# Which experts are read in converted form, how block 8 is routed, and who does the first copies and last statistics, in an eight-core decoder trunk

### Which function is being tuned?

```python
def reference(x, w_in, b_in, ..., w_router, router_bias, w_gate, w_up, w_down, ln2_g, ln2_b):
    for l in range(DEPTH):                                   # DEPTH = 2
        mix = hybrid_mixer(x, w_in[l], ...)                  # 1024 -> 2048, gMLP half and conv half, -> 1024
        x = layer_norm(DEEPNORM_ALPHA * x + mix, ln1_g[l], ln1_b[l])
        ffn = grouped_moe(x, w_router, router_bias, w_gate[l], w_up[l], w_down[l])
        x = layer_norm(DEEPNORM_ALPHA * x + ffn, ln2_g[l], ln2_b[l])
    return x

def grouped_moe(x, w_router, router_bias, w_gate, w_up, w_down):   # 16 experts, 1024 -> 512 -> 1024, top 2
    scores = softmax(t @ w_router)
    ...  # best group of 4 by the sum of its top-2, then the top-2 experts in it; gates renormalised
    h = silu(t @ w_gate[e]) * (t @ w_up[e])
    out = sum_e combine[:, e] * (h @ w_down[e])
```

### Which lines change?

Four things change. (1) `STAGED` names experts 4, 5, 7, 8, 10, 11, 13, 14 of the walk in place of 0, 1, 2, 3, 6, 8, 10, 12, still eight of them, and every converted unit is read by a SyncE DMA (before: only units 0 to 10, the others by GpSimd). (2) Routing runs in groups (0), (1,2), (3,4,5), (6,7), (8) in place of (0), (1,2), (3,4,5), (6,7,8). (3) At the start the first two weight loads no longer wait for the small parameter loads, the transposed-input copies of blocks 0 and 1 go to ACT, and some of layer 0's parameter preparation and the last diagonal matrix go to POOL. (4) In the last layer norm, tiles with even numbers get mean and variance by two ACT passes with an accumulated output, and all tiles multiply by gamma on DVE, where the program before could choose POOL.

```diff
--- before.py
+++ after.py
@@ -330,7 +330,7 @@
 NB = 256
 NU = 16
 NPRE = 11
-STAGED = (0, 1, 2, 3, 6, 8, 10, 12)
+STAGED = (4, 5, 7, 8, 10, 11, 13, 14)
 UNIT = 8192
 ORDER = tuple((q % 4) * 4 + q // 4 for q in range(16))
 NJ = CAP // 128
@@ -501,6 +501,11 @@
             return S.add("act", lambda e: e.activation(out=out, in_=in_, func=func, **kw),
                          reads=[in_, bias, scale], writes=[out], dur=d)
 
+        def acc(out, in_, func, bias, accum):
+            kw = {} if bias is None else {"bias": bias}
+            return S.add("act", lambda e: e.activation(out=out, in_=in_, func=func, accum_out=accum, **kw),
+                         reads=[in_, bias], writes=[out, accum], dur=0.34 + ncols(out) / 1000.0)
+
         def vdur(eng, out, two):
             n = ncols(out)
             if eng == "pool":
@@ -675,13 +680,14 @@
             cp("dve", P["Ch"][:, :, :], pb)
             banks.put(bk, T1())
             yield
+            be = "pool" if l == 0 else "dve"
             for half in range(2):
                 for r in (0, 32, 64):
                     rf = rowf[:, half * 768:half * 768 + 768]
-                    cp("dve", rt[:, :], rf)
+                    cp(be, rt[:, :], rf)
                     cp("dve", P["brow"][r:r + 1, half * 768:(half + 1) * 768], rt[r:r + 1, :])
                     if r < 64:
-                        tt("dve", rf, rf, rt[:, :], ALU.subtract)
+                        tt(be, rf, rf, rt[:, :], ALU.subtract)
                     yield
             done(("params", l))
             l1_load(l)
@@ -704,13 +710,13 @@
                        after=after, nbytes=2 << 20)
 
         def weights_thread(l):
-            if l == 0:
-                yield (lambda: 0.0 if "early" in F else None)
             for (u, src) in ((0, w_in_d[l, 3]), (1, w_in_d[l, 2]), (2, w_in_d[l, 0]), (3, w_in_d[l, 1]),
                              (9, w_out_d[l, 0]), (10, w_out_d[l, 1])):
                 if l > 0:
                     yield W(("un", l - 1, u))
-                load_unit(u, src, F["early"] if l == 0 else ())
+                if l == 0 and u == 2:
+                    yield (lambda: 0.0 if "early" in F else None)
+                load_unit(u, src, F["early"] if l == 0 and u > 1 else ())
                 F[("w", l, u)] = T1()
                 yield 0.0
 
@@ -736,7 +742,7 @@
             for cc in range(4):
                 for (k0, k1) in ((0, 16), (16, CW)):
                     nk = k1 - k0
-                    tt("dve", Dk[cc][:, k0:k1, :], cmat[:, :].unsqueeze(1).to_broadcast([128, nk, 128]),
+                    tt("pool" if l == 0 and cc == 3 else "dve", Dk[cc][:, k0:k1, :], cmat[:, :].unsqueeze(1).to_broadcast([128, nk, 128]),
                        cw3[:, k0:k1, cc].unsqueeze(2).to_broadcast([128, nk, 128]), ALU.mult)
                     yield
                 done(("dk", l, cc))
@@ -760,16 +766,28 @@
                 bounds_check=bound[0], oob_is_err=False), reads=[idx, in_], writes=[], dma=True, extra_deps=after,
                 dur=1.1, nbytes=nbytes)
 
-
-        def ln_tile(xt, g_bc, b_bc, eps, split=False):
+        junk_t = [None]
+
+
+        def ln_tile(xt, g_bc, b_bc, eps, split=False, tail=0):
             q = yield from lnq.get()
             st, mv, r = q
-            for c in range(2):
-                bn_stats(st[:, 6 * c:6 * c + 6], xt[:, c * 512:(c + 1) * 512])
-            yield
-            bn_aggr(mv[:, :], st[:, :])
-            yield
-            tsc("dve", mv[:, 1:2], mv[:, 1:2], eps, None, ALU.add)
+            if tail == 2:
+                acc(junk_t[0], xt, AF.Identity, None, mv[:, 0:1])
+                yield
+                tsc("dve", mv[:, 0:1], mv[:, 0:1], 1.0 / D, None, ALU.mult)
+                tsc("dve", st[:, 0:1], mv[:, 0:1], -1.0, None, ALU.mult)
+                yield
+                acc(junk_t[0], xt, AF.Square, st[:, 0:1], mv[:, 1:2])
+                yield
+                tsc("dve", mv[:, 1:2], mv[:, 1:2], 1.0 / D, eps, ALU.mult, ALU.add)
+            else:
+                for c in range(2):
+                    bn_stats(st[:, 6 * c:6 * c + 6], xt[:, c * 512:(c + 1) * 512])
+                yield
+                bn_aggr(mv[:, :], st[:, :])
+                yield
+                tsc("dve", mv[:, 1:2], mv[:, 1:2], eps, None, ALU.add)
             yield
             poolpow(r[:, 0:1], mv[:, 1:2], 1)
             yield
@@ -787,7 +805,7 @@
             act(xt, xt, AF.Identity, bias=r[:, 1:2], scale=r[:, 0:1])
             lnq.put(q, T1())
             yield
-            tt("pool" if S.free["pool"] + 1.4 < S.free["dve"] else "dve", xt, xt, g_bc, ALU.mult)
+            tt("pool" if S.free["pool"] + 1.4 < S.free["dve"] and not tail else "dve", xt, xt, g_bc, ALU.mult)
             yield
             tt("dve", xt, xt, b_bc, ALU.add)
             yield
@@ -947,7 +965,8 @@
                     tr(pt[:, k, :], xc[:, k * 128:(k + 1) * 128], identb[:, :])
                 xciR.put(xc, T1())
                 yield
-                any_cp(xTb[bi % 2][:, :, j * 128:(j + 1) * 128], pt)
+                (cp("act", xTb[bi % 2][:, :, j * 128:(j + 1) * 128], pt) if l == 0 and bi < 2 else
+                 any_cp(xTb[bi % 2][:, :, j * 128:(j + 1) * 128], pt))
                 banks.put(bk, T1())
                 done(("xT", l, bi, j))
                 if bi not in full:
@@ -1243,7 +1262,7 @@
             def r_thread():
                 if l == 0:
                     yield W("fills")
-                for bs in ((0,), (1, 2), (3, 4, 5), (6, 7, 8)):
+                for bs in ((0,), (1, 2), (3, 4, 5), (6, 7), (8,)):
                     if bs[0] not in full:
                         continue
                     tiles = [(b2, j) for b2 in bs for j in range(blocks[b2][1])]
@@ -1300,7 +1319,7 @@
                     if u // 3 in STAGED:
                         yield (lambda u=u: RUN.now if u in staged[l] else None)
                         src, op = staged[l][u]
-                        dma("sp" if u < 11 else "pool", units[u % NU], src, after=[op] + first_rows(u), nbytes=1 << 20)
+                        dma("sp", units[u % NU], src, after=[op] + first_rows(u), nbytes=1 << 20)
                     else:
                         load_unit(u % NU, usrc(l, u), first_rows(u))
                     G[("u", u)] = T1()
@@ -1539,6 +1558,7 @@
         def final(l):
             A.reset()
             tiles = [A.alloc((128, D), F32) for _ in range(16)]
+            junk_t[0] = A.alloc((128, D), F32)
 
             def tile(bi, j, i):
                 xt = tiles[i - 1]
@@ -1547,7 +1567,10 @@
                 dma("sp" if j == 0 else "act", xt, x1d[i * 128:(i + 1) * 128, :],
                     after=[d for g in range(4) for d in y_adds[l][g][-NJ:]], nbytes=1 << 19)
                 yield
-                yield from ln_tile(xt, l2g_bc, l2b_bc, EPS / ALPHA ** 2)
+                if i % 2:
+                    yield from ln_tile(xt, l2g_bc, l2b_bc, EPS / ALPHA ** 2, tail=1)
+                else:
+                    yield from ln_tile(xt, l2g_bc, l2b_bc, EPS / ALPHA ** 2, tail=2)
                 out_dmas.append(dma("sp", out_d[(i - 1) * 128:i * 128, :], xt, nbytes=1 << 19))
 
             for bi in range(1, nblk):
```

### What does the profiler show before the change?

One profiled execution on the slowest core, in us unless ns is written; L12 is line 12 of the kernel. 1 busy time (PEld: TensorE's weight loads), 2 busy tenths in 40 slices (PEclk: granted clock), 3 DMA queues, 4 the chain that ended last, 5 costly groups with the idle time before them and its releaser, 6 DMA issues.

```text
span 1949.2 us, 29617 instructions; the slowest of 8 cores (1882.5 to 1949.2 us)
## 1 busy us (share of the span) xinstructions
PE 1416.7 (73%) x9662; PEld 960.0 (49%) x9662; DVE 940.7 (48%) x1958; ACT 634.9 (33%) x890; POOL 692.7 (36%) x828
## 2 busy tenths in 40 slices
PE   2998797797717787776849978997851688877910
PEld 1776675675514444444437756665631345444500
DVE  6557476466641232221557777776542122222257
ACT  0444345252302232222335544453320222222322
POOL 1332134225124343532334336335104344444346
PEclk9877798998758898987979979989865899988965
DMA  8465877953427999999644767774532999997483
GB/s 149 107 103 76 163 88 123 154 92 127 157 66 143 207 229 200 210 175 192 113 120 66 128 143 97 147 158 60 194 125 52 189 221 223 215 172 155 77 246 140
DMA packets 65142, 282.80 MB, mean 145 GB/s; under 512 B 17501, under 2 KB 19029, under 8 KB 49612
## 3 DMA queue, kind: packets, MB, share of 16 engines
q0 software_dynamic: 38304, 191.37, 57.0%
q1 hardware_dynamic: 24382, 84.33, 12.8%
q10 hardware_dynamic: 2286, 5.02, 0.7%
HBM read 333.82 MB, written 135.17 MB: 241 GB/s over the span
## 4 chain that ended last, share of the span: by engine, by line
PE 41%; DMA 27%; DVE 11%; issue 11%; POOL 3%; ACT 3%; ACTq 1%; another core or an unknown queue 1%; DVEq 1%; POOLq 0%; SPq 0%
PE ps L478 36%; DMA arena<-x1b,tcol 17%; PE ps L484 5%; DVE arena L523 3%; DMA arena<-x 3%; DMA arena<-x1d 2%; ACT arena L501 2%; DMA x1d<-arena,tcol 2%; DMA x1d<-arena 2%; DVE arena L519 2%; DVE lnst L551 1%; DVE rsc L523 1%; ACTq L226 1%; DVE arena L515 1%
## 5 line engine op out<-in xcount | busy, mean ns | idle before, releaser
L478 PE MATMUL ps<-arena 128*128 128x256 bf16 (+4 forms) x7412 | 1194.2, 321 | 85.7 <-ACT arena L501 23.5
L478 PEld LDWEIGHTS ps<-arena 128*128 128x128 bf16 x7412 | 733.1, 102 | 489.7 <-issue 174.8
L501 ACT ACTIVATE arena<-ps 128x384 f32<-128x384 f32 (+2 forms) x289 | 192.2, 673 | 504.8 <-PE ps L478 264.4
L752 POOL DMA_INDIRECT x1d<-arena,tcol x96 | 154.1, 1606 | 321.8 <-DVE arena L513 142.7
L484 PE MATMUL ps<-identb,arena 128*128 128x128 bf16 x1040 | 95.1, 261 | 197.2 <-DMA arena<-x1b,tcol 136.8
L523 DVE TENSOR_TENSOR arena<-arena,ps 128x384 bf16<-128x384 f32 x128 | 70.8, 554 | 298.8 <-PE ps L478 276.7
L484 PEld LDWEIGHTS ps<-identb,arena 128*128 128x128 bf16 x1040 | 83.4, 119 | 213.7 <-issue 209.9
L501 ACT ACTIVATE arena<-ps,pcol 128x256 bf16<-128x256 f32 (+4 forms) x208 | 88.3, 460 | 196.2 <-PE ps L478 172.3
L523 DVE TENSOR_TENSOR arena<-arena,lnp 128x1024 f32<-128x1024 f32 (+1 forms) x108 | 138.5, 1292 | 27.9 <-ACT arena L501 22.6
L501 ACT ACT_TABLE_LOAD x75 | 96.2, 1283 | 162.8 <-issue 91.5
L529 DVE COPY arena<-ps 128x1024 bf16<-128x1024 bf16 (+1 forms) x68 | 46.7, 689 | 202.9 <-PE ps L484 202.7
(11 more groups left out here) (121 smaller groups left out, 1049.1 us busy)
## 6 DMA issues: line engine op xcount, KB each, us to landing
arena<-wst POOLq DMA_DIRECT2D x26, 1024.0 KB
arena<-wst SPq DMA_DIRECT2D x22, 1024.0 KB, 7.6
x1d<-arena SPq DMA_DIRECT2D x33, 512.0 KB, 8.2
wst<-w_gate POOLq DMA_DIRECT2D x16, 1024.0 KB
wst<-w_up POOLq DMA_DIRECT2D x16, 1024.0 KB
wst<-w_down POOLq DMA_DIRECT2D x16, 1024.0 KB
arena<-w_gate POOLq DMA_DIRECT2D x16, 1024.0 KB
arena<-w_up POOLq DMA_DIRECT2D x16, 1024.0 KB
```

What stands on the lines that cost most here:

```text
L478: return S.add("pe", lambda e: e.matmul(out, lhsT, rhs, start=start, stop=stop), reads=[lhsT, rhs], writes=[out], dur=d)
L501: return S.add("act", lambda e: e.activation(out=out, in_=in_, func=func, **kw), reads=[in_, bias, scale], writes=[out], dur=d)
L752: return S.add("pool", lambda e: e.indirect_dma_start(out=dst, out_offset=bass.IndirectOffsetOnAxis(ap=idx, axis=0), in_=in_, in_offset=No ...
```

### What were the times without the change?

| | value |
|---|---|
| time, median of 3 runs | 1952.06 us (1946.85 to 1973.56) |
| profiled execution, its time / span of slowest core (core 7) | 1950.81 us / 1949.2 us |
| spans of the 8 cores | 1882.5 to 1949.2 us |
| PE / DVE / ACT / POOL busy share | 73% / 48% / 33% / 36% |
| software queue: bytes, share of 16 DMA engines | 191.37 MB, 57.0% |
| hardware queue q1: bytes, share | 84.33 MB, 12.8% |
| chain that ended last, gathered rows (`arena<-x1b,tcol`) | 17% of the span |
| last 95 us: 32 `bn_stats` on DVE | 21.8 us, 686 ns each |
| last 95 us: 21 / 11 layer-norm multiplies and adds on DVE / POOL | 1716 / 2687 ns each |
| last 95 us: 16 normalising passes on ACT | 1236 ns each |

### What was expected?

It took full DMA engines to bound the expert stages, with PE the next limit. Terms of 55, 18, 8 and 0 us made 81, less a quarter for stalls 61, thus 1891 us, range 1850 to 1932.

### Did it help?

Run time went down by 4.8%.

The kernel takes 1861.88 us (median of 4 runs, 1856.32 to 1897.51) where the kernel before takes 1949.45 us in the same comparison. The ratio is 0.9516, with a 95% interval of 0.9415 to 0.9616: 4.8% faster, 88 us by the medians.

A forecast was written before the change was run, and what follows sets the result against it.

The forecast's parts named there:

- The forecast of the mechanism: Expert stages: DMA engines always busy while PE is not; a direct unit takes 6.5 us, a converted one 3.3 us.
- the main term: Expert stages: eleven units a layer at 3.2 us less, 35 us of DMA time; 25 to 30 us a layer taken, 55 in all.
- This cut: Expert stages: PE becomes the limit before all 35 us a layer shows, so 25 to 30 us are taken.
- Routing: Behind the last routing decision: 4 scatters in place of 12 give 12 us a layer, 24 in all; 18 after extra DVE cost.
- Start: First 100 us of the kernel: earlier weights and copies on ACT should give about 8 us.
- Tail: Last layer norm: eight tiles lose 1.4 us of statistics, up to 11 POOL multiplies come to DVE; counted 0.
- The quarter taken off "for stalls": Whole kernel: a quarter off the 81 us sum for stalls that come in its place, leaving 61 us.
- The strongest objection: Software queue: 11 direct loads ahead of scatters and first gathers start experts 30 us later; about 1975 us; slower had chance 0.07.

### Why was the prediction right, and which terms were off?

**Main cause, shown.** Of the 16 experts of a layer eight are read from a bf16 copy, converted beforehand; the changed list puts them where the DMA engines are full. In the expert stages 22 units of 1 MB (11 a layer) are read as bf16 instead of float32, and with the list of converted experts changed alone the kernel went from 1958.9 to 1875.8 us (ratio 0.9557) and the expert stages from 391 to 359 us and from 368 to 326 us, 74 us together. The whole change took 88 us off by the medians and 77 us off these two stages. The forecast of the mechanism was right: DMA engines busy all the time while PE is not, and a unit that takes them twice as long when it is read as float32 and converted. Whether it is the bytes read or the conversion that costs was not separated. The wait that shows it, PE waiting for gathered rows (55.0 of 260 us before, 22.6 with the new list, core 7), the prediction did not name. The symptom could be read the wrong way: PE waits for gathers, and gathers go through the same queue as the weights, so it looks as if the weights should get a queue of their own. With SyncE reading the converted units and the old list the kernel was slightly slower (ratio 1.0056), with the expert stages 18 and 13 us longer and the DMA engines busy for 93% of 600 to 860 us in place of all of it. The Trainium skill, page "DMA: Bandwidth & Descriptors", section "Issuing engines are not separate DMA queues", says that DMAs started by different engines run on the same 16 DMA engines and interleave; the runs agree in that moving the reads to another issuer gained nothing, while turning 22 direct units into converted ones gained 74 us. The loss of the moved reads does not follow from that sentence, and no run here explains it.

**The size of the main term.** The prediction took 3.2 us off each unit, from the two levels of the rate in the DMA view (about 150 and 300 GB/s). Measured were 3.4 us (74 us over 22 units). The full 70 us that its own price gives was then cut to 55, because PE was expected to become the limit. This cut was wrong: PE's busy time in 600 to 760 us rose from 122 to 142 of 160 us and its granted clock from 0.87 to 0.90 on the slowest cores (138 us and 0.90 on core 7 alone, where it was 122 and 0.87), so PE had room for all of it. This is the term that was mis-sized, by some 20 us.

**Routing.** With the last block of tokens, block 8, routed by itself, only 4 scatters of router entries are left behind the flag in place of 12. The prediction counted 12 us a layer for that, 18 in all after a deduction. From the flag to the gather the whole change saved 12 us in the first layer and 9 in the second. (A scatter holds GpSimd for 0.97 us and the next one starts 0.27 us later, so 8 of them are 10 us; the prediction's 1.5 us each came from a stretch with a landing in it, and 19.3 us over 12 are 1.6.) But in the first layer all of it was lost again, and in the second the flag came 5 us later, so about 5 us are left of the 18. Alone, with nothing else changed, the split gave its 13 us there, since the scatters of blocks 6 and 7 fell into idle time of GpSimd. In the whole change they stand ahead of the layer norm's last reciprocal root (`lnr`) in GpSimd's list, and block 8 waits for them; which of the other parts moved them there was not tried. This is the chain of waits of the kernel after, core 7 (start, us, what; `gd` are the scatters):

```profile
532.42 0.97 POOL gd L764
533.65 0.97 POOL gd L764
534.89 0.97 POOL gd L764
536.13 0.97 POOL gd L764
537.37 0.98 POOL gd L764
538.35 0.62 POOL lnr L563
539.37 0.82 ACT arena L501
```

And this is what DVE and then PE lose by it in the same execution (timelines of DVE and of PE):

```profile
527.64 0.15 DVE L518 TENSOR_SCALAR lnmv<-lnmv 128x1 f32<-128x1 f32 x1
539.06 0.21 DVE L520 TENSOR_SCALAR lnr<-lnmv,lnr 128x1 f32<-128x1 f32 x1 [11.27 <-POOL lnr L563]
```

```profile
541.92 1.08 PE L484 MATMUL ps<-ident,arena 128*128 128x128 f32 x4 [19.79 <-DVE arena L528]
```

The variance was ready at 527.8 us; its root was taken at 538.4. The gap of about 20 us on PE is there on all 8 cores (19.8 to 20.1 us). With blocks 6, 7 and 8 routed together again and all else of the change kept, the flag came 9 us earlier and the first gather at the same time, 564.8 us (565.0).

**Start.** The prediction gave it 8 us, for weights loaded earlier and first copies on ACT. It gained nothing and cost something: with only the start and the last layer norm changed, the 500th matmul came at 102.3 us in place of 97.3 and the first layer's flag 11 us later. The step that failed is that earlier weights and copies on ACT let PE start earlier. The parameters of the convolution now share the DMA engines with the two early weight loads. PE, core 7, first before, then after:

```profile
13.59 0.44 PE L484 MATMUL ps<-ident,stB 124*128 124x124 f32 x1 [5.51 <-DMA stB<-conv_w]
```

```profile
23.29 0.44 PE L484 MATMUL ps<-ident,stB 124*128 124x124 f32 x1 [15.19 <-DMA stB<-conv_w]
```

These parameters come 10 us later on this core and 7 us later in the mean (12.4 and 19.8 us), and with them all that DVE and PE build from them. That the early loads are the reason is argued from their being in flight then; no run took them back alone. This lag is also not what delays the flag: by the 2500th matmul, near 400 us, it can't be seen any more (392.6 to 404.0 us in the three kernels with the changed start, 397.6 to 404.5 us in the five others). What delays it is again the order: in all three kernels with the changed start, GpSimd's twelve scatters of blocks 3 to 5 stand ahead of an operation of the group norm (`L520`) that the mixer's output projection waits for. PE, then the chain of waits, kernel after, core 7:

```profile
445.27 1.01 PE L478 MATMUL ps<-arena 128*128 128x512 bf16 x2 [14.81 <-DVE arena L524]
```

```profile
438.98 0.97 POOL gd L764
440.22 0.97 POOL gd L764
441.23 1.10 POOL arena L520 x2
442.40 1.04 ACT L501
443.70 0.64 ACT arena L501
444.44 0.70 DVE arena L524
445.27 4.30 PE ps L478 x12
```

In the kernel before no core but one has a gap of PE over 10 us between 410 and 465 us; in the kernel after all eight have one of 14.8 to 16.5 us, and the matmuls 2500 to 2800 take 60 us in place of 47. (In the kernel before the same scatters run from 441 to 456 us on core 7, ahead of such an operation too, but PE has other work meanwhile.) How much of these 13 us reaches the flag is less sure: it came 11 us later with the start and the last layer norm changed alone, but 5 us later in the whole change with blocks 6 to 8 routed together. Which of the start's several edits moved the scatters was not tried.

**Tail.** The last layer norm takes half of its statistics to ACT and all of its multiplies to DVE. The prediction counted 0 for it, since the multiplies that leave GpSimd load DVE. The tail behind the last scatter-add fell by 5 us, with only the start and the last layer norm changed (86.9 to 82.1) as with the whole change (81.9). The layer-norm multiplies and adds and the statistics left on DVE, kernel after, core 1, 1760 to 1855 us (count, busy us, mean ns):

```profile
L528 DVE TENSOR_TENSOR arena<-arena,lnp 128x1024 f32<-128x1024 f32 x32 | 37.9, 1216 | 0.4 <-ACT arena L501 0.4
...
L556 DVE BATCH_NORM_STATS2 lnst<-arena 128x6 f32<-128x512 f32 x16 | 11.1, 691 | 16.0 <-DMA arena<-x1d 15.1
```

DVE does all 32 multiplies and adds in 37.9 us, 1216 ns each, where it did 21 in 36.0 us, 1716 ns each, while GpSimd did the other 11. So the 11 more cost DVE 2 us and not the up to 19 counted, and the statistics that went to ACT took 10.7 us off it (21.8 to 11.1). What the two parts of the tail are worth by themselves was not tried.

**The total.** The terms before the discount were 55 + 18 + 8 + 0 = 81 us; measured by stage were 77 for the experts, 21 for the way to the gathers, 5 for the tail, and 20 lost before the flags. The quarter taken off "for stalls" stood for real stalls, of about that size, but the main term was short by as much, so 1891 us came out 29 us too long. That it came no further off is in part luck: the 8 us that the start did not give were made up by 3 us more between the flags and the gathers and 5 us of the tail, which the prediction had at nothing. The strongest objection, that the eleven direct loads ahead of the experts hold up the scatters and first gathers, did not come true: with the list changed alone, and so these loads in GpSimd's queue, the first gather came at 564.0 us (563.2 before), 28.6 us after the flag (27.3).

### What carries over to other kernels?

When a copy in a cheaper form can be had for only part of the weights, spend it on those that are read while the DMA engines are full, and let the full-price reads fall into idle stretches; here moving the reads to another engine gained nothing. When a wait names one transfer (here the gathers), look at what fills the engines around it before giving it another queue. An added instruction off the critical path is free only where it stands behind the urgent ones in its engine's order: look in the trace at what the in-order engine does next, after every combination of edits.

### What was not expected of the hardware?

A multiply or add of DVE over 128x1024 float32 takes 1216 ns where GpSimd has no such work, and 1716 ns in the mean where GpSimd does 11 of the passes beside it (2687 ns each): the two together did 32 passes in 36.0 us of DVE and 29.4 us of GpSimd, and DVE alone does them in 37.9 us. The mean hides two kinds: of the 21 passes of DVE on core 7 fourteen take 1.17 to 1.23 us, five take 2.9 to 3.3 us, each of them beside a pass of GpSimd for most of its time, and two lie between. Two of the fourteen run beside a GpSimd pass too, so being beside one does not always cost. Sharing this work between the two engines took 2 us off DVE.

Reading the converted units through SyncE with the old list made the expert stages longer by 18 and 13 us, and the 16 DMA engines, always busy before, were busy for 93% of 600 to 860 us. No run here settles what leaves them idle.
